# The 32 expert passes of a mixture-of-experts stage: a loop with branches replaced by 32 straight-line slots in order of load

**Trace summary.** The page is one execution under the profiler, slowest core; times in us unless marked ns, Lnnn a source line. Parts: engine busy times, 40 slices in busy tenths (PEclk is TensorE's granted clock), DMA queues, the critical chain, the costliest instruction groups (busy, mean ns, idle before and its releaser), DMA issues. The chain is left out here.

```text
span 3656.0 us, 43499 instructions
## 1 busy us (share of the span) xinstructions
PE 2743.1 (75%) x16220; PEld 2288.0 (63%) x16221; DVE 765.6 (21%) x1850; ACT 451.8 (12%) x938; POOL 448.4 (12%) x952
## 2 busy tenths in 40 slices
PE   8997999999877565776567755777686877568664
PEld 4455777654437565666567755777686777568654
DVE  1003222222453121111111111121121111111212
ACT  2002222211310000000000100001010001000001
POOL 6502860000010000000000000000000000000001
PEclk9997555799988787888788877888788888789877
DMA  5116000400064465364556755566576655644553
GB/s 147 43 46 152 1 1 0 150 23 23 1 243 154 128 199 165 107 201 153 160 157 197 242 170 158 186 196 210 176 234 213 204 174 185 200 157 146 167 161 111
DMA packets 470806, 524.79 MB, mean 144 GB/s; under 512 B 33027, under 2 KB 439811, under 8 KB 470188
## 3 DMA queue, kind: packets, MB, share of 16 engines
q1 hardware_dynamic: 455328, 473.39, 38.9%
q0 software_dynamic: 13536, 41.96, 5.3%
q10 hardware_dynamic: 1324, 0.81, 0.1%
HBM read 479.93 MB, written 48.24 MB: 144 GB/s over the span
## 5 line engine op out<-in xcount | busy, mean ns | idle before, releaser
L1650 PE MATMUL ps<-xT,we 128*128 128x128 f32 (+7 forms) x8192 | 1075.9, 296 | 0.0
L1650 PEld LDWEIGHTS ps<-xT,we 128*128 128x128 f32 x8192 | 1068.7, 198 | 6.7
L1665 PE MATMUL ps<-ident,xg 128*128 128x128 f32 x368 | 95.2, 430 | 760.6 <-issue 759.5
L1665 PEld LDWEIGHTS ps<-ident,xg 128*128 128x128 f32 x368 | 67.6, 219 | 783.4 <-issue 774.2
L1650 PE MATMUL ps<-act,we 128*128 128x128 f32 (+7 forms) x4096 | 520.5, 289 | 0.0
L1650 PEld LDWEIGHTS ps<-act,we 128*128 128x128 f32 x4096 | 513.6, 191 | 3.3
L1755 DVE TENSOR_SCALAR glu<-ps,b1T 128x128 f32<-128x128 f32 (+1 forms) x256 | 104.7, 409 | 764.2 <-PE ps L1650 764.2
L1775 DVE TENSOR_SCALAR xT<-ps,g_moe 128x128 f32<-128x128 f32 (+1 forms) x128 | 44.8, 404 | 814.8 <-PE ps L1665 814.8
L1580 POOL DMA_INDIRECT acc_dram<-orow,sx x48 | 76.3, 1589 | 1046.7 <-ACT orow L1818 1037.0
L1834 ACT ACTIVATE sg<-glu 128x256 f32<-128x256 f32 (+1 forms) x128 | 65.3, 510 | 1055.9 <-DVE glu L1755 1055.9
L1784 DVE TENSOR_SCALAR outT<-ps,b2T 128x128 f32<-128x128 f32 (+1 forms) x256 | 104.6, 409 | 409.4 <-PE ps L1650 407.2
(11 more groups left out here) (294 smaller groups left out, 2186.1 us busy)
## 6 DMA issues: line engine op xcount, KB each, us to landing
we<-in_w SPq DMA_DIRECT2D x384, 1024.0 KB, 7.3
wa<-in_w_in SPq DMA_DIRECT2D x4, 2048.0 KB, 10.3
skew_dram<-line_dram SPq DMA_DIRECT2D x8, 576.0 KB, 9.6
xrow<-in_x SPq DMA_DIRECT2D x8, 512.0 KB, 5.8
wa<-in_w_xkv SPq DMA_DIRECT2D x2, 2048.0 KB, 8.1
bias<-skew_dram SPq DMA_DIRECT2D x8, 512.0 KB, 6.1
wd<-in_w_out SPq DMA_DIRECT2D x4, 1024.0 KB, 13.0
h<-in_x SPq DMA_DIRECT2D x1, 4096.0 KB, 17.4
```

Source lines behind the costliest of these rows:

```text
L1650: last = nc.tensor.matmul(out, m.we[s][:, k, (j % 2) * P:(j % 2 + 1) * P], moving[:, k, 0:W], start=(k == 0), stop=(k == KC - 1))
L1665: last = nc.tensor.transpose(m.ps[:, q % 2, width * i + P * half:width * i + P * half + P], (m.xg0, m.xg1)[half][:, k * P:(k + 1) * P], m. ...
```

**Timings so far.**

| | us |
|---|---|
| median of 3 runs | 3652.19 (3651.44 to 3652.81) |
| span of the profiled execution | 3656.0 |
| TensorE busy with products, whole kernel | 2743.1 |
| first and last product of the experts' first layer | 1131.0 and 3589.6 |
| start of the last product of the second layer | 3604.8 |

**Task.**

```python
def expert_block(args):
    xb, e = args
    hb = xb @ w1[e] + b1[e]
    x_glu = jnp.minimum(hb[:, :D_FF], SWIGLU_LIMIT)
    x_lin = jnp.clip(hb[:, D_FF:], -SWIGLU_LIMIT, SWIGLU_LIMIT)
    act = x_glu * jax.nn.sigmoid(SWIGLU_ALPHA * x_glu) * (x_lin + 1.0)
    return act @ w2[e] + b2[e]
```

**Patch.** Phase E also sorts the experts by their number of tokens. Phase F becomes straight-line code of 32 slots, each with a width fixed at build time; which expert a slot works on is read from the sorted list. The order takes the fullest, the emptiest, the second fullest and so on (14 wide and 14 narrow slots in turn, then 4 narrow ones). A wide slot multiplies as before, at widths of 132 to 256. A narrow slot takes the transposed rows as the stationary operand and 512 columns of the weights as the moving one; its biases enter by 6 products of one or two rows, and its activations are transposed ahead of the second layer, in place of its results behind it. The weights use a ring of 14 buffers. The preload of the first expert's weights waits for the sorted list. Tokens beyond a slot's width are worked off afterwards by a loop that a flag skips when there are none.

```diff
-STEP = 8
-WIDTHS = tuple(range(P, WIN + 1, STEP))
-L1S, SLOTS = 8, 12
+RANK_WIDTH = (256, 224, 200, 168, 164, 164, 160, 160, 160, 156, 144, 136, 136, 132) + (P,) * 18
+RANK = tuple(r for i in range(14) for r in (i, 31 - i)) + (17, 16, 15, 14)
+SLOT_WIDTH = tuple(RANK_WIDTH[r] for r in RANK)
+PIECES, RING = 12, 14
+PRELOADED = PIECES
+NARROW = E - 1
...
-        sp.wait_ge(filled, 16)
-        for s in range(SLOTS):
-            sp.dma_start(m.we[s][:], slot_source(a, s, 0)).then_inc(m.w_in[s], 16)
+        sp.wait_ge(filled, 18)
+        sp.wait_ge(sorted_ok, 1)
+        first = sp.alloc_register("expert_first")
+        sp.reg_load(first, m.slot_e[0:1, RANK[0]:RANK[0] + 1])
+        for i in range(PRELOADED):
+            load_piece(sp, m, a, 0, i, sp.snap(first, min_val=0, max_val=E - 1))
...
+        key = (m.key[:, 0], m.key[:, 1])
+        ch.link(v.scalar_tensor_tensor(out=key[0], in0=m.pref[0:1, NB, :], scalar=float(E), in1=m.rev[:], op0=ALU.mult, op1=ALU.add))
+        for r in range(4):
+            top = m.ranked[:, 8 * r:8 * r + 8]
+            ch.link(v.max(top, key[r % 2]))
+            if r < 3:
+                ch.link(v.match_replace(key[(r + 1) % 2], top, key[r % 2], -1.0))
+        ch.link(v.tensor_copy(m.slot_i[:], m.ranked[:]))
+        v.tensor_scalar(m.slot_e[:], m.slot_i[:], E - 1, E - 1, ALU.bitwise_and, ALU.bitwise_xor).then_inc(sorted_ok, 1)
...
+def piece_source(a, s, i, e):
+
+
+    if SLOT_WIDTH[s] > P:
+        if i < 8:
+            lo = F * (i % 2) + WIN * (i // 2)
+            src = a.w1[bass.ds(e, 1), :, lo:lo + WIN]
+        else:
+            lo = WIN * (i - 8)
+            src = a.w2[bass.ds(e, 1), :, lo:lo + WIN]
+        return src.rearrange("o (k p) n -> p (o k) n", p=P)
+    if i < 8:
+        c, part, half = i // 4, i // 2 % 2, i % 2
+        src = a.w1[bass.ds(e, 1), 512 * half:512 * half + 512, F * part + 512 * c:F * part + 512 * c + 512]
     else:
-        lo = WIN * (s - L1S)
-        src = a.w2[bass.ds(e, 1), :, lo:lo + WIN]
+        half, n = divmod(i - 8, 2)
+        src = a.w2[bass.ds(e, 1), 512 * half:512 * half + 512, 512 * n:512 * n + 512]
     return src.rearrange("o (k p) n -> p (o k) n", p=P)
...
-        each_task(sp, m, "sp", body)
+        regs = [sp.alloc_register("expert_sp0"), sp.alloc_register("expert_sp1")]
+        sp.wait_ge(init_f, 4)
+        for s in range(E):
+            reg = regs[s % 2]
+            sp.reg_load(reg, m.slot_e[0:1, RANK[s]:RANK[s] + 1])
+            e = sp.snap(reg, min_val=0, max_val=E - 1)
+            if not wide[s]:
+                held = [t for t in range(s) if not wide[t] and t % 2 == s % 2]
+                if held:
+                    sp.wait_ge(rows_done, 2 * narrow_before[held[-1] + 1])
+                load_rows(sp, m, a, s, e, row_in[s % 2])
+            for i in range(PIECES):
+                n = PIECES * s + i
+                if n < PRELOADED:
+                    continue
+                if n >= RING:
+                    piece_used(sp, n - RING)
+                load_piece(sp, m, a, s, i, e)
+
+        flag = sp.alloc_register("more_sp")
+        sp.wait_ge(need_ok, 4)
+        sp.reg_load(flag, m.need_any[0:1, 0:1])
+        with sp.If(sp.snap(flag, min_val=0, max_val=1) > 0):
...
+        def narrow(s):
+            x_ready(s)
+            if s:
+                pe.wait_ge(l1_free, free_before[s])
+            loads = sum(1 for t in range(s) if not wide[t] and t % 2 == s % 2)
+            pe.wait_ge(row_in[s % 2], 16 * 6 * (loads + 1))
+            for r in range(4):
+                k = 2 if r >= 2 else 1
+                last = nc.tensor.matmul(m.ps[:, r, :], m.ones[32 * r:32 * r + k, :], m.brow[32 * r:32 * r + k, s % 2, :],
+                                        start=True, stop=False, skip_group_check=True)
+            last.then_inc(rows_done, 1)
+            for c in range(2):
+                for part in range(2):
+                    for half in range(2):
+                        i = 4 * c + 2 * part + half
+                        piece_ready(s, i)
+                        view = piece_view(m, s, i)
+                        for k in range(4):
+                            last = nc.tensor.matmul(m.ps[:, 2 * part + c, :], m.xT[:, 4 * half + k, 0:P], view[:, k, :], start=False,
+                                                    stop=(half == 1 and k == 3), skip_group_check=True)
+                        last.then_inc(l1_full, 1)
+                    if c == 0 and s and wide[s - 1]:
+                        rows_out(s - 1, part)
+                    if c == 1 and part == 0:
+                        act_in(s, 0)
+
+            second_free(s)
+            for n in range(2):
+                last = nc.tensor.matmul(m.ps[:, 4 + n, :], m.ones[32 * n:32 * n + 1, :], m.crow[32 * n:32 * n + 1, s % 2, :],
+                                        start=True, stop=False, skip_group_check=True)
+            last.then_inc(rows_done, 1)
+            for half in range(2):
+                if half:
+                    act_in(s, 1)
+                    if s + 1 < E:
+                        x_in(s + 1)
+                t_copied(pe, at[("A", s, half)])
+                for n in range(2):
+                    i = 8 + 2 * half + n
+                    piece_ready(s, i)
+                    view = piece_view(m, s, i)
+                    for k in range(4):
+                        last = nc.tensor.matmul(m.ps[:, 4 + n, :], m.actT[:, 4 * half + k, 0:P], view[:, k, :], start=False,
+                                                stop=(half == 1 and k == 3), skip_group_check=True)
+                    last.then_inc(l2_full, 1)
+
...
+        def broad(s):
+            W = SLOT_WIDTH[s]
+            x_ready(s)
             for j in range(JF):
+                bank = m.ps[:, j % 4, :]
+                if j >= 4:
+                    pe.wait_ge(l1_free, free_before[s] + j - 3)
+                elif j == 0 and s:
+                    pe.wait_ge(l1_free, free_before[s])
                 for part in range(2):
+                    i = 2 * (j // 2) + part
+                    if j % 2 == 0:
+                        piece_ready(s, i)
+                    view = piece_view(m, s, i)
+                    for k in range(KC):
+                        last = nc.tensor.matmul(bank[:, part * WIN:part * WIN + W], view[:, k, (j % 2) * P:(j % 2 + 1) * P], m.xT[:, k, 0:W],
+                                                start=(k == 0), stop=(k == KC - 1))
                 last.then_inc(l1_full, 1)
+                if j in (1, 3) and s and wide[s - 1]:
+                    rows_out(s - 1, j // 2)
+            if s + 1 < E:
+                x_in(s + 1)
+
...
-        done = each_task(pe, m, "pe", body)
...
+        x_in(0)
+        for s in range(E):
+            (broad if wide[s] else narrow)(s)
+
+        flag = pe.alloc_register("more_pe")
+        pe.wait_ge(need_ok, 4)
+        pe.reg_load(flag, m.need_any[0:1, 0:1])
+        with pe.If(pe.snap(flag, min_val=0, max_val=1) > 0):
```

More of the change, by code:

```diff
@@ L24 @@
 P = 128
+E = 32
 D = 1024
@@ L215, in memory @@
     at("hi", 189, [P, 4, 2, WIN])
-    places = [8 * i if i < 6 else 64 + 8 * (i - 6) for i in range(SLOTS)]
+    places = [8 * i if i < 7 else 64 + 8 * (i - 7) for i in range(RING)]
     m["we"] = [at(f"we{i}", kib, [P, KC, WIN]) for i, kib in enumerate(places)]
[L219 to L226, removed]
+    at("xT", 120, [P, KC, WIN])
+    at("actT", 128, [P, KC, WIN])
+    at("act", 136, [P, 2, 512])
+    at("outT", 140, [P, KC, WIN])
+    at("orow0", 148, [P, D])
+    at("orow1", 152, [P, D])
+    at("lim", 156, [1, E, NB])
+    at("over", 157, [1, E, NB])
+    at("need", 158, [1, E * NB], I32)
+    at("need_any", 159, [1, 1], I32)
+    at("held_f", 159.125, [1, E])
+    at("mask", 159.25, [P, 2])
+    at("gx", 159.375, [P, 3, 2], I32)
+    at("sx", 159.5, [P, 3, 2], I32)
+    at("gs", 159.625, [P, 3, 2])
+    at("b1s", 159.75, [P, 3, 16])
+    at("b2s", 160, [P, 3, KC])
+    at("widths", 168.5, [P, E])
+    at("at_row", 168.625, [P, NB])
+    at("rev", 168.75, [1, E])
+    at("key", 168.875, [1, 2, E])
+    at("ranked", 169.125, [1, E])
+    at("slot_i", 169.25, [1, E], I32)
+    at("slot_e", 169.375, [1, E], I32)
     at("idx_g", 171, [P, WIN], I32)
@@ L1475, in _ @@
         g.iota(m.tok1[:], [[P, NB]], base=1, channel_multiplier=1, allow_small_or_imprecise_dtypes=True)
+        g.iota(m.rev[:], [[-1, E]], base=E - 1, channel_multiplier=0, allow_small_or_imprecise_dtypes=True).then_inc(consts, 1)
+        g.iota(m.at_row[:], [[P, NB]], base=0, channel_multiplier=1, allow_small_or_imprecise_dtypes=True).then_inc(consts, 1)
+        for width in sorted(set(RANK_WIDTH)):
+            run = slice(RANK_WIDTH.index(width), RANK_WIDTH.index(width) + RANK_WIDTH.count(width))
+            last = g.memset(m.widths[:, run], float(width))
+        last.then_inc(consts, 1)
         g.iota(m.dumpid[:], [[0, WIN // 2], [P, 2]], base=DUMP + 1, channel_multiplier=1, allow_small_or_imprecise_dtypes=True).then_inc(consts, 1)
```

(242 more changed lines are left out.)

507 lines of the change are left out of this document (280 added, 227 removed).

**Outcome.** The kernel now needs 22.0% less time.

| | before | after |
|---|---|---|
| median, us | 3652.5 (4 runs) | 2841.43 (2839.35 to 2842.34, 4 runs) |
| ratio | | 0.7803 (0.7742 to 0.7864) |
| span of the profiled execution, us | 3656.0 | 2839.5 |

The kernel is 22% faster, and faster than the whole range of the prediction. The page after answers the earlier trace rows; its first lines are the span, TensorE's busy time, and the busy tenths and granted clock in 40 slices.

A forecast was written before the change was run, and what follows sets the result against it. TensorE's gaps between expert tasks were taken to set the end, with weight transfers as second limit: 3652 - 760 + 36 - 5 + 5 + 64 = 2992 us, taken as 2975 us, range 2900 to 3090.

The forecast's parts named there:

- The gap, 760 us: TensorE's idle time ahead of each next task's first transposes, read as loop end and jumps; 759.5 us over 32 tasks, all removed.
- Busy time that stays: Narrow task's products beside the gap, taken at their profiled 30.06 and 14.46 us; wide slots unchanged but for -5 us.
- Narrow slots, + 36 us: Each of 18 narrow slots about 2 us longer: products 41.3 instead of 44.5 us, six bias products adding 5.2 us.
- Waits, 64 us allowed: Waits the gap used to hide (weights, a gather, activations between the layers), allowed at 2 us a slot.
- The sort, 5 us: Sorting the experts by number of tokens adds about 5 us.
- DMA as second limit, 78%: Experts' weights 1210 us plus gathers and adds at most 194 us, in a stage shrinking to 1800 us; transfers mostly keep up.
- The other side: Gap is instruction fetch, as slow in straight-line code, and leftover tokens cost spill passes of about 100 us; about 3800 us; slower: 0.05.

**Why the prediction was wrong.**

The main cause of the result is what the prediction named: TensorE stood still for 759.5 us at the head of the expert tasks, in its own way from one copy of the task to the next, and straight-line code has none of that. The kernel before, written out on all five engines with nothing else changed, took 2826.99 us, the changed kernel 2841.43 us. The direction held; the sum of 2992 us came out 151 us too high (2975 us was then taken without a reason). The step that failed is the size of what stays beside the gap: the products were taken at the length they had behind it, the bias products at too high a price, and waits were added that did not come.

- **The gap, 760 us.** Idle time of TensorE in the stage fell by 746.5 us, net of what came in its place. The reading of issue as jumps through TensorE's own code held: with TensorE alone in its loop the kernel took 3650.62 us with 753.9 us of such waits. What the prediction did not see is that TensorE was not alone. With TensorE alone written out the kernel took 3212.16 us, and TensorE waited 306 us for VectorE, which stood still for 10.8 us a task in its own loop. Of the 830 us between 3656 and 2827 us, writing out TensorE alone gave 444 us, by one execution, and the rest came only once the other engines were straight too.
- **Busy time that stays, the first term that failed and the largest.** The prediction took the products and transposes beside the gap at their length in the rows of before. But those lengths carried the gap's aftermath: in the kernel before a narrow task's eight transposes ran in two groups of 1.11 and 1.12 us, where eight take 1.04 us in the kernel written out, and the granted clock of the stage was 0.84, between the two levels of 1.2 and 2.4 GHz. The same products written out were busy 1640.3 us in place of 1724.8, at a clock of 1.00: 84.5 us that the prediction left out. All but 3 us of them lie in the transposes and the first layer, right behind the gap.
- **Narrow slots, + 36 us.** The six bias products were put at 0.43 us an instruction, 5.2 us a slot. They took 1.07 + 1.06 = 2.1 us, since the four of the first layer ran in about the time of two: 55 us less over 18 slots. In return 512 columns at a time save less than forecast: the 44.5 us of before contained the slow start, and at the full clock the old form takes 28.7 + 14.3 = 43.0 us against 41.6 us, so 1.4 us are gained and not 3.2, 32 us over 18 slots the other way.
- **Waits, 64 us allowed.** TensorE's waits inside the stage come to 15.5 us after its first transposes, so 48 us of this never came. The longest was 1.4 us, for a copy of transposed rows; the longest for a gather was 1.3 us, and there was none for weights.
- **The sort, 5 us.** The first transposes began at 1127.04 us in place of 1127.33 us; nothing was lost.
- **DMA as second limit, 78%.** Measured 77% of the stage at 255 GB/s, without one wait for weights. That transfers keep up held; that the share agrees is partly luck, as both its parts were too large (1285 of 1669 us, not 1400 of 1800). With slots in plain order of load all transfers came to 298 GB/s at 89%, still without a wait for weights.
- **The other side.** Neither a spill pass nor slow fetching of straight-line code occurred. The larger instruction queue moved 1.49 MB in place of 7.14 MB, and 2.10 MB with the old products written out.

Together: 84.5 + 55 + 48 + 5 - 32 = 160.5 us, within 5 us of what has to be explained: the span fell by 816.5 us, and the sum had it fall by 660, which leaves 156.5 us. The other parts of the change brought no time of their own: the kernel before written out, with its own order, product form and 12 buffers, took 14 us less than the change, on another chip. The alternation of wide and narrow slots is worth 31 us against plain order of load (2872.16 us), 27 us of them waits that wide slots in a row bring in the changed code. What the sort and the slots of fixed width bring is that straight code also serves an input with other loads, with a loop for the tokens beyond a slot's width; no other input was timed.

The Trainium skill, "Runtime: NRT & Kernel Launch", section "Instruction fetch mechanics", says that instructions are fetched ahead in sequence in blocks of 16 KiB, and that a taken branch out of the current window must fetch its target before work goes on. The traces agree: 16.4 KB a packet, 436 packets with the loops against 128 for the same products written out, and a loss that follows the engine whose code has the branches. No run here parts the fetch from the jump itself. The Trainium skill's "Advanced Engine Details and Errata", section "Control Flow Timing", has a compare-and-branch at about 108 ns; the shortest gap at the end of a pass here is 5.6 us, and the gaps grow by 5.3 us a skip, so for this loop the measurement decides.

**What to carry to other kernels.**

Idle time labelled issue that recurs at the head of each pass of a branching loop can be the engine's own way through its code, as it was here; compare the gaps by what the branches skip, then write the loop out on every engine, since an engine whose gap is shorter lies hidden under the longest one. When such a gap goes, also take back what it did to the work behind it: size the remaining work from stretches at the full granted clock. Parts that come along in the same rewrite (another product form, a longer ring, a new order) deserve a run of their own: here all of them together brought nothing over the old kernel written out. And compare the changed stage itself, since the part ahead of it can differ from one execution to the next by more than the edit is worth: with two copies of the task in place of 17 it began 72 us earlier in the one execution taken, which hid a stage that was 66 us longer.

**What the runs showed of the hardware.**

- A skip over code in TensorE's instruction stream took 5.3 us on average over none to seven skips. The gap behind a narrow task was 16 to 18 us where the skipped part was 16 copies of the task and where it was a single one. VectorE, with two copies of its code, lost 10.8 us a pass.
- The expert stage is sensitive to idleness twice: 762 us of it cost another 84.5 us of busy time at a lower granted clock, all but 3 us of it in the work right behind the gaps.
- Four bias products of one or two rows, in different row groups of the array (partitions 0, 32, 64 and 96), took 1.07 us, and two such products 1.06 us. That the row groups run side by side would explain it; it was not isolated.
- With narrow slots in a row all transfers came to 298 GB/s, at a DMA share of 0.89, and TensorE never waited for weights.
